# Cached keys turned in place by VectorE, scores on 32x32 tiles, and cached values in three pieces

**Profiler page.** The page is one execution under the profiler, slowest core; times in us unless marked ns, Lnnn a source line. Parts: engine busy times, 40 slices in busy tenths (PEclk is TensorE's granted clock), DMA queues, the critical chain, the costliest instruction groups (busy, mean ns, idle before and its releaser), DMA issues.

```text
span 1425.7 us, 22438 instructions
## 1 busy us (share of the span) xinstructions
PE 1378.7 (97%) x7953; PEld 578.8 (41%) x7954; DVE 519.8 (36%) x1162; ACT 243.6 (17%) x435; POOL 24.4 (2%) x45
## 2 busy tenths in 40 slices
PE   5999999999999999999999999999999999999996
PEld 2655666665443333333333333333333333333332
DVE  2211356554683232333233332323332332323325
ACT  0001334443021111111111111111111111111111
POOL 0000000000030000000000000000000000000000
PEclk9999999999999999999999999999999999999998
DMA  9949548999939899999999999999999999998981
GB/s 357 370 183 349 201 162 319 415 425 384 349 138 359 359 421 414 425 427 423 425 426 427 427 372 372 414 425 426 427 424 425 428 426 427 423 425 325 419 345 37
DMA packets 62917, 524.78 MB, mean 368 GB/s; under 512 B 8732, under 2 KB 10325, under 8 KB 22762
## 3 DMA queue, kind: packets, MB, share of 16 engines
q1 hardware_dynamic: 58896, 517.61, 88.5%
q0 software_dynamic: 2160, 5.96, 1.2%
q10 hardware_dynamic: 1834, 0.84, 0.3%
HBM read 520.92 MB, written 3.46 MB: 368 GB/s over the span
## 4 chain that ended last, share of the span: by engine, by line
PE 81%; DMA 11%; issue 4%; DVE 2%; SPq 1%; ACT 0%; ACTq 0%; DVEq 0%; POOLq 0%
PE ps L1882 29%; PE ps L1962 14%; PE ps L1373 6%; DMA arena<-in_w_up 6%; PE ps L1820 5%; DMA arena<-in_cache_v 4%; PE ps L1436 3%; PE ps L1774 3%; PE ps L1664 3%; PE ps L1874 2%; PE ps L1606 2%; PE ps L1433 2%; PE ps L1778 2%; PE ps L1892 2%; DMA arena<-by_distance 1%
## 5 line engine op out<-in xcount | busy, mean ns | idle before, releaser
L1882 PE MATMUL ps<-arena 128*64 128x512 f32 x2048 | 453.0, 599 | 3.3 <-DMA arena<-in_w_up 3.3
L1882 PEld LDWEIGHTS ps<-arena 128*64 128x64 f32 x2048 | 144.6, 138 | 309.3 <-issue 300.9
L1962 PE MATMUL ps<-arena 128*64 128x512 f32 x1024 | 226.8, 595 | 0.1
L1373 PE MATMUL ps<-arena 128*128 128x128 f32 (+4 forms) x1071 | 149.6, 280 | 19.9 <-DVE arena L793 11.2
L1293 DVE TENSOR_SCALAR arena<-ps 128x512 f32<-128x512 f32 (+1 forms) x35 | 24.2, 691 | 369.9 <-PE ps L1882 308.3
L1373 PEld LDWEIGHTS ps<-arena 128*128 128x128 f32 (+4 forms) x1071 | 114.7, 142 | 84.1 <-issue 48.9
L1962 PEld LDWEIGHTS ps<-arena 128*64 128x64 f32 x1024 | 70.9, 137 | 150.1 <-issue 150.1
L736 ACT ACTIVATE arena<-arena 128x512 f32<-128x512 f32 (+1 forms) x35 | 22.1, 632 | 445.0 <-DVE arena L1293 445.0
L1228 DVE TENSOR_TENSOR arena<-arena,ps 128x512 f32<-128x512 f32 x32 | 22.1, 690 | 192.6 <-PE ps L1811 192.6
L1436 PE MATMUL ps<-arena 128*128 128x320 f32 x288 | 83.0, 440 | 1.8 <-DVE arena L821 1.8
L1820 PE MATMUL ps<-arena 64*128 64x512 f32 x288 | 79.7, 637 | 0.0
(11 more groups left out here) (271 smaller groups left out, 981.2 us busy)
## 6 DMA issues: line engine op xcount, KB each, us to landing
arena<-in_w_up SPq DMA_DIRECT2D x128, 2048.0 KB, 15.8
arena<-in_w_down SPq DMA_DIRECT2D x128, 1024.0 KB, 13.8
arena<-in_w_ada SPq DMA_DIRECT2D x12, 2048.0 KB, 17.5
arena<-in_cache_k SPq DMA_DIRECT2D x16, 1536.0 KB, 14.3
arena<-in_cache_v SPq DMA_DIRECT2D x16, 1536.0 KB, 9.5
arena<-in_w_in SPq DMA_DIRECT2D x6, 2048.0 KB, 21.9
arena<-in_cache_k SPq DMA_DIRECT2D x32, 192.0 KB, 12.8
arena<-in_cache_v SPq DMA_DIRECT2D x32, 192.0 KB, 10.7
```

Of the source, the lines that this page charges most:

```text
L1373: return nc.tensor.transpose(o, i, ident[0:n, 0:n])
L1882: ins = mm(bank(part)[64 * h:64 * h + 64], xe_t[:, 0, at:at + 64], up_w[:, k, FF * part + 512 * h:FF * part + 512 * h + 512], start=False, ...
L1962: ins = mm(bank(3)[64 * h:64 * h + 64], a_t[:, 0, at:at + 64], dn_w[:, kk, 512 * h:512 * h + 512], start=kk == 0, stop=kk == KC - 1)
```

**Old kernel.**

| | us |
|---|---|
| time, median of 3 runs | 1428.52 (1428.37 to 1430.8) |
| the profiled execution's own time | 1427.44 |
| its span in the profile | 1425.7 |
| TensorE busy | 1378.7 (97%) |
| VectorE busy | 519.8 (36%) |
| ScalarE busy | 243.6 (17%) |
| transfers over the span | 368 GB/s |

**Task.**

```python
BRANCHES = ((128, 1), (512, 4), (2048, 16))      # (w, d): query t reads t, t-d, ..., t-w

def dilated_attention_sample(q, k_new, v_new, cache_k, cache_v, rel_bias):
    kc = jnp.concatenate([cache_k, k_new.astype(cache_k.dtype)], axis=1)
    vc = jnp.concatenate([cache_v, v_new.astype(cache_v.dtype)], axis=1)
    for w, d in BRANCHES:
        nj = w // d
        j = jnp.arange(nj + 1)
        idx = n_past + jnp.arange(n_new)[:, None] - j[None, :] * d
        kg = kc[:, jnp.maximum(idx, 0)]
        vg = vc[:, jnp.maximum(idx, 0)]
        bias = rel_bias[t5_bucket(j * d)]
        logits = jnp.einsum('bthe,btjhe->bhtj', q, kg).astype(jnp.float32) * scale
        logits = logits + jnp.transpose(bias).astype(jnp.float32)[None, :, None, :]
        p, s, lse = softmax_stats(logits, valid[None, None])
        o = jnp.einsum('bhtj,btjhe->bthe', p, vg.astype(jnp.float32)) / ...
    return merge_branches(outs, lses)

def hybrid_layer(...):
    u = x * (1 + scale1) + shift1
    q, k, v, gb, gc, h = jnp.split(u @ w_in, SPLITS, axis=-1)
    o = dilated_attention_prompt(q, k, v, rel_bias)  # or dilated_attention_sample
    ...
    mix = jnp.concatenate([attn, conv], axis=-1) @ w_o
    x = layer_norm(DEEPNORM_ALPHA * x + (1 + gate1) * mix, ln1_g, ln1_b)
    ffn = moe(u2, ...)                               # top 4 of 32 experts
```

**Modification.** The keys get two buffers. VectorE transposes each 32x32 block of a buffer in place, so that of each block of 128 rows the 32 partitions 32a to 32a+31 hold 32 features of 32 keys. The buffer of batch b is loaded with batch b+2 when the scores of b are done, and turned within the work on b. TensorE no longer turns keys. The queries are first repeated on the four partition groups (`q_rep`) and laid into `q_wide`, 24 groups of 32 features with 32 columns each, of which 8 are not zero. The scores are 96 products of 32x32 tiles, four row groups into four PSUM banks, three column groups in each, 320 columns wide. The maximum is then found in four pieces. The cached values are released and loaded in three pieces, with a semaphore each. The inverse roots of the prompt's norm are taken after batch 6, no longer after batch 0.

```diff
-        k_sb = view(KX, KB, DA)
         VX = KX + KB * DA
         v_sb = view(VX, KB, DA)
         KTX = VX + KB * DA
-        kt_sb = view(KTX, AC, NCACHE)
-        MX = KTX + AC * NCACHE
-        assert MX <= 24576
+        k_buf = [view(KX, KB, DA), view(KTX, KB, DA)]
+        MX = KTX + KB * DA
+        FG = DA // 32
+        q_wide = view(MX, FG, 32)
+        assert MX + FG * 32 <= 24576
...
+        q_rep = view(P, FG, NTOK - SEQ)
...
 
-            def load_all(cache, sb, b, done):
-                load_low(cache, sb, b, 0, done)
-                load_low(cache, sb, b, 1, done)
-                load_high(cache, sb, b, done)
-
             sp.wait_ge(*used(len(RING) - SLOTS + 1))
-            load_low(ck, k_sb, slice(0, 1), 0, k_low_in[0])
-            load_low(ck, k_sb, slice(0, 1), 1, k_low_in[1])
-            load_high(ck, k_sb, slice(0, 1), k_high_in)
+
+            def load_keys(b):
+
+                par, which = b % 2, slice(b, b + 1)
+                load_low(ck, k_buf[par], which, 0, k_low_in[par][0])
+                load_low(ck, k_buf[par], which, 1, k_low_in[par][1])
+                load_high(ck, k_buf[par], which, k_high_in[par])
+
+            load_keys(0)
             sp.wait_ge(*used(len(RING) - SLOTS + 3))
             sp.wait_ge(proj_done, LATE + CC)
-            load_all(cv, v_sb, slice(0, 1), v_in)
+            for half in range(2):
+                load_low(cv, v_sb, slice(0, 1), half, v_low_in[half])
+            load_high(cv, v_sb, slice(0, 1), v_high_in)
...
 
-            def load_keys(cache, b, before):
-
+            def load_values(b, used):
                 for half in range(2):
-                    sp.wait_ge(kt_done, before * 18 + AC * half + AC)
-                    load_low(cache, k_sb, b, half, k_low_in[half])
-                sp.wait_ge(kt_done, before * 18 + 3 * AC)
-                load_high(cache, k_sb, b, k_high_in)
-
-            def load_values(b, used):
-                sp.wait_ge(v_used, used)
-                load_all(cv, v_sb, b, v_in)
-
-            load_keys(ck, slice(1, 2), 0)
+                    sp.wait_ge(v_used, used * 3 - 2 + half)
+                    load_low(cv, v_sb, b, half, v_low_in[half])
+                sp.wait_ge(v_used, used * 3)
+                load_high(cv, v_sb, b, v_high_in)
+
+            sp.wait_ge(proj_done, len(UNITS))
+            load_keys(1)
 
             sp.wait_ge(out_kv, 96)
             sp.wait_ge(sb_done, 1)
             sp.dma_start(wo_sb, wo_d).then_inc(wo_in, 16)
-            load_keys(ck, slice(2, 3), 1)
+            sp.wait_ge(s_done, 1)
+            load_keys(2)
             for b in range(1, NB - 1):
+                if b < NB - 2:
+                    sp.wait_ge(s_done, b + 1)
+                    load_keys(b + 2)
                 load_values(slice(b, b + 1), b)
-                if b < NB - 2:
-                    load_keys(ck, slice(b + 2, b + 3), b + 1)
...
+            act.wait_ge(vec_out, 64)
+            act.wait_ge(qr_done, 1)
+            for g in range(4):
+                ins = nc.scalar.copy(q_rep.rearrange("p (c g) t -> p g c t", g=4)[:, g],
+                                     bank(3 + g, 0, AC * 64).rearrange("p (c t) -> p c t", c=AC))
+            ins.then_inc(qr_ready, 1)
...
-            def act_batch(b, more):
+            def act_batch(b):
                 act.wait_ge(s_max, b + 2)
                 nc.scalar.activation(prob[0:96, :], prob[0:96, :], ACT.Exp, bias=st[0:96, 14:15],
                                      accum_out=st[0:96, 15:16]).then_inc(s_exp, 1)
-                if more:
-                    act_turned(0, b + 1)
-                    act_turned(1, b + 1)
-                    act_turned(2, b + 1)
                 act.wait_ge(st_done, b * 3 + 1)
                 nc.scalar.copy(pt_sb[:, 0:5, :], bank(5, 0, 480).rearrange("p (a b) -> p a b", a=5)).then_inc(st_act, 1)
 
             act_norm(0)
-            with act.Fori(0, NB - 1) as b:
-                act_batch(b, True)
-            act_batch(NB - 1, False)
+            with act.Fori(0, NB) as b:
+                act_batch(b)
...
+            def turn_keys(par, js):
+                part = k_buf[par][:, js, :].rearrange("p j d -> p (j d)")
+                return v_.transpose(part, part)
+
+            def turn_group(par, group, times):
+
+                dve.wait_ge(k_low_in[par][group] if group < 2 else k_high_in[par], times * (16 if group < 2 else 64))
+                turn_keys(par, slice(4 * group, min(4 * group + 4, KB))).then_inc(k_ready, 1)
...
-                for n in first_keys(s):
-                    if n % 2 == 0:
-                        dve_first_turned(n)
+                j = s - LAG
+                if 0 <= j < KB:
+                    if j % 4 == 0:
+                        dve.wait_ge(k_low_in[0][j // 4] if j < 8 else k_high_in[0], 16 if j < 8 else 64)
+                    ins = turn_keys(0, slice(j, j + 1))
+                    if j in (3, 7, KB - 1):
+                        ins.then_inc(k_ready, 1)
...
-            def queries(cols):
+            def queries(cols, own):
 
                 for par in range(2):
                     for half in range(2):
                         lo = 16 * par + 8 * half
                         ins = v_.tensor_copy(qbd[64 * half:64 * half + 64, par:AC:2, lo:lo + 8],
                                              q_t[64 * half:64 * half + 64, par:AC:2, cols])
+                wide = q_wide.rearrange("p (j m h) w -> p j m h w", j=3, m=4)
+                for m in range(4):
+                    ins = v_.tensor_copy(wide[:, :, m, :, 8 * m:8 * m + 8],
+                                         q_rep.rearrange("p (j m h) t -> p j m h t", j=3, m=4)[:, :, m, :, own])
                 ins.then_inc(qbd_ready, 1)
 
-            queries(slice(SEQ, SEQ + NS))
-
+            dve.wait_ge(qr_ready, 1)
+            queries(slice(SEQ, SEQ + NS), slice(0, NS))
+            turn_group(1, 0, 1)
...
             mean_squares(0)
+            turn_group(1, 1, 1)
+            turn_group(1, 2, 1)
...
-            def dve_batch(b, first, more):
+            def dve_batch(b, par, times, first, more, turns=True):
                 dve.wait_ge(s_done, b + 1)
 
                 at = b * -NS + SB - 64
-                v_.scalar_tensor_tensor(prob[0:96, NCACHE:NCACHE + 64], ps[0:96, NCACHE:NCACHE + 64], 1.0,
+                v_.scalar_tensor_tensor(prob[0:96, NCACHE:NCACHE + 64], bank(4, 0, 64)[0:96], 1.0,
                                         s_bias[0:96, bass.ds(at, 64)], ALU.mult, ALU.add)
-                V(v_.tensor_tensor_reduce(prob[0:96, 0:NCACHE], ps[0:96, 0:NCACHE], s_bias[0:96, 0:NCACHE], 1.0, -3e38,
-                                          ALU.add, ALU.max, st[0:96, 12:13]))
-                V(v_.tensor_reduce(st[0:96, 13:14], prob[0:96, NCACHE:NCACHE + 64], AX.X, ALU.max))
-                v_.tensor_scalar(st[0:96, 14:15], st[0:96, 12:13], st[0:96, 13:14], -1.0, ALU.max, ALU.mult
-                                 ).then_inc(s_max, 1)
-                if more and not first:
-                    queries(bass.ds(b * NS + SEQ + NS, NS))
+                blocks = [rows.rearrange("p (j a k) -> p j a k", a=4, k=32) for rows in
+                          (prob[0:96, 0:NCACHE], s_bias[0:96, 0:NCACHE])]
+                for a in range(4):
+                    ins = v_.tensor_tensor_reduce(blocks[0][:, :, a], bank(a, 0, 32 * KB)[0:96].rearrange("p (j k) -> p j k", k=32),
+                                            blocks[1][:, :, a], 1.0, -3e38, ALU.add, ALU.max, st[0:96, 18 + a:19 + a])
+                V(ins)
+                V(v_.tensor_reduce(st[0:96, 22:23], prob[0:96, NCACHE:NCACHE + 64], AX.X, ALU.max))
+                V(v_.tensor_reduce(st[0:96, 12:13], st[0:96, 18:23], AX.X, ALU.max))
+                v_.tensor_scalar(st[0:96, 14:15], st[0:96, 12:13], -1.0, None, ALU.mult).then_inc(s_max, 1)
+                if more:
+                    queries(bass.ds(b * NS + SEQ + NS, NS), bass.ds(b * NS + NS, NS))
                 if not first:
                     mask_output(b - 1)
-                if more:
-                    dve_turned(0, b + 1)
-                if not first:
                     keep_output(b - 1)
-                if more:
-                    dve_turned(1, b + 1)
-                    dve_turned(2, b + 1)
-                if first:
-                    queries(slice(SEQ + NS, SEQ + 2 * NS))
+                if turns:
+                    turn_group(par, 0, times)
                 dve.wait_ge(st_done, b * 3 + 2)
                 v_.tensor_copy(pt_sb[:, 5:10, :], bank(6, 0, 480).rearrange("p (a b) -> p a b", a=5)).then_inc(st_dve, 1)
                 dve.wait_ge(st_done, b * 3 + 3)
                 v_.tensor_copy(pt_sb[0:64, KB, :], bank(7, 256, 352)[0:64]).then_inc(st_dve, 1)
+                if turns:
+                    turn_group(par, 1, times)
+                    turn_group(par, 2, times)
                 dve.wait_ge(s_exp, b + 1)
                 V(v_.reciprocal(st[0:96, 17:18], st[0:96, 15:16]))
```

(83 more changed lines are left out.)

**Estimate beforehand.** Transfers of cached keys and values were taken as the bound, 18.58 us a batch; some 10 of 13.6 us idle transfer time come back and shift everything behind: 1418.5 us, range 1411 to 1431; faster 0.74, same 0.07, slower 0.19.

**Outcome.** Run time stayed within half a per cent, down by 0.37%.

The changed kernel took 1422.8 us (median of 14 runs, 1418.5 to 1427.6) beside 1429.3 us of the kernel before: ratio 0.9963, 95% interval 0.9951 to 0.9975. It is faster by 0.37%, about 5.3 us (the medians differ by 6.5 us), where 10 us were forecast. The profile after is that of the fastest of the 14 runs.

The account below looks back on a forecast made before the run.

Parts of the forecast that it names:

- the credit for idle transfers: Between 190 and 250 us 13.6 us of transfer time lie unused; two key buffers bring some 10 us back.
- everything behind shifts by what came back, and whole: All work behind the 190 to 250 us stretch comes earlier by the some 10 us won there.
- took the tail for TensorE's: At the end of the cached attention TensorE sets the time, so pieces of values gain little more.
- priced at 4.6 us: A batch's scores, 192 records of 320 columns, take 4.6 us if twelve tiles run together.
- Taking its key turns away can't shorten that period: TensorE is busy 19.88 of 20 us, but transfers set the 18.58 us between waits for values; removing turns gains nothing there.
- Pieces of values gain little: Cached values released and loaded in pieces gain little beyond the shift, since the tail is TensorE's.
- The strongest rival, row groups one after another: Scores take 18.2 us, a batch over 22.8; seven batches lose 29 us against 10 won: about 1448 us; slower 0.19.
- 0.23 us for 256 columns alone: Cost of one 256-column product alone, from sixty value records taking 4.55 us, three tiles wide; basis for pricing the scores.
- VectorE fits: VectorE's turns, 10.4 us a batch, replace about 5 us of evictions: some 15 of the 18.58 us period.
- the 1.35 of the evictions: VectorE's turns of 7680 elements a batch priced at its eviction rate, 691 ns for 512: 10.4 us.

**Why the forecast had the direction and missed the size.**

The main cause of the gain is that TensorE no longer turns the cached keys. The parts that go with this, keys asked for early and values in pieces, are needed for it to show. With 60 idle turns put back into the work on each of the first seven batches the kernel took 1437.8 us, 1.0064 of the kernel before: slower than before the change, and 15 us above the changed kernel. With the values loaded and awaited whole again it took 1440.3 us (1.0088), and with the keys of batch 2 asked for some 6 us later 1435.0 us (one run). Each undone alone costs more than the 5.3 us won, so their prices cannot be added, and the share of each in the gain is not shown.

The two profiles show where the gain stands. Counted from the first scores of the prompt's attention, the output projection begins 4.1 us earlier, and 3.6 of these are won ahead of the products of the bias table, at the end of the prompt's attention (up to 191.30 and 189.97 us both need 47.79 us). There the kernel before turned the sixty blocks of the first batch's keys in TensorE's chain (7.4 us of turns from 193.65 us on, a few others among them). The changed kernel has 2.8 us for repeating the queries in their place. From the bias table's products to the output both need nearly the same, 147.3 and 146.8 us. Lines of the chains, before and then after:

```profile
193.65 1.97 PE ps L1373 x16
...
204.19 1.93 PE ps L1576 x4
```

```profile
196.44 2.81 PE ps L1530 x32
```

The gain stayed at about half because the transfers' lead is not handed on at the end. Transfers moved 65.2 MB from 130 us to the wait for the values of batch 5, where they had moved 62.3. But keys now go ahead of the values, so the lead lay in keys that were ready early, and this wait ended where it had ended before (327.80 us before, 327.52 after; batches are counted from 0). The lead shows in the values of batch 6: the transfers before the output were done at 339.5 us, no longer at 346.3. TensorE was not ready for them. After the wait for the values of batch 5 it needs 18.56 us to the output projection: the rest of the products 3.5, the outputs' way through VectorE and the probabilities' turns 2.6, scores 7.4, all products of batch 6 5.0. With seven eighths of the last scores left out the output began 3.7 us earlier, behind a transfer.

- The step that failed first is the credit for idle transfers. Of the 13.6 us of idle transfer time between 190 and 250 us 10 were to come back, and 3.6 to stay in the waits for the bias table and the first two scores. 6.8 came back and 6.8 stayed: 4.0 ahead of the first scores and 2.8 after them, where the next keys wait for scores to end. Delay there is dear: with the keys of batch 2 asked for some 6 us later they land later, VectorE turns them (8.5 us a batch) and only then takes the maximum of batch 1, and the output began 7.8 us later.
- The second: that everything behind shifts by what came back, and whole. The waits for the values did not shift, as said, and the forecast took the tail for TensorE's and kept it as long as it was; but the last scores are part of it. They were priced at 4.6 us and took 6.8.
- "Taking its key turns away can't shorten that period" was right for the period (18.6 us from one wait's end to the next before, 18.5 to 18.6 after) and wrong as a judgement of the part: the turns stood ahead of the first batch, in the first batches and behind the last long wait, where no transfer hides them. The forecast put this at nothing, and most of the gain by the count above stands there. That its direction came true is in part luck.
- "Pieces of values gain little" failed by far: without them the output began 16.6 us later.
- The strongest rival, row groups one after another with 18.2 us a batch, did not come. 192 records took 4.94 us at the high clock. The forecast's 0.23 us for 256 columns alone, itself an estimate from products three tiles wide, makes 0.285 us for 320 columns and 54.7 us for all; that is about 11 side by side. The Trainium skill, "TensorE: Matmul & The Clock Gate", section "Measured speedup vs the span model", has 10.6 times for sixteen such tiles and 6.32 for nine; the trace agrees that row and column groups run together, and by this estimate twelve tiles gain more here.
- VectorE fits, as forecast: 14.47 of 20 us in the middle of the stage (13.4 in a period of 18.51) where 15 were expected. The 15 mix a figure per 20 us with others per batch; per batch they come to 14.3. A turn takes 1.09 us for 1000 elements, not the 1.35 of the evictions.

A second term that the forecast did not have is the clock. It was 1.00 throughout the stage before. After, with waits of 1.77 us for values and 0.3 to 0.6 us for VectorE just ahead, it stands at the lower level in part of the last scores. TensorE in windows of 1 us after (us, busy (x instructions), PEclk, DMA share, GB/s):

```profile
334.00:335.00 1.00, 1.00 (x33) 0.50 1.07 393
...
338.00:339.00 1.00, 1.00 (x60) 1.00 0.30 123
```

33 records in a microsecond at 0.50 and 60 at 1.00: the same scores took 4.94 us in batch 4, at 1.00, and 6.87 us in batch 7, so the clock lengthened the last ones by 1.9 us. In the run with 60 idle turns a batch put back TensorE worked without a pause ahead of the last scores, the clock was 1.00, and they took 4.94 us again. Its window of all engines (PE, PEld, DVE, ACT, POOL, PEclk, DMA share, GB/s):

```profile
330.00:350.00 20.00, 19.18 (x390) 14.89 (x374) 10.48 (x30) 3.35 (x4) 0.00 (x0) 1.00 0.68 262
```

What a steady clock would be worth in the whole time is not shown: a run with idle products ahead of the waits for values added more TensorE work than it saved (1.0031 of the kernel before), and its last scores still ran in part at the lower level.

**What to carry to other kernels.**

A period bound by transfers says little about the first and the last rounds: there the same work stands in the open, and a change of the loop is won or lost there. Follow the chain from the last wait to the end of the stage, with the new work in it, before a lead of the transfers is counted as time. Where a buffer is read in one go and refilled, ask what fills the queue between its last reader and its reload; here the output began 16.6 us later without the three pieces, and 9.9 of these arose behind the wait for the values of batch 5.

**What the hardware showed beyond the forecast.**

In the first round of scores TensorE stopped for over 2 us, with nothing to wait for that the profile shows. The timeline of the changed kernel:

```profile
211.45 4.72 PE L1550 MATMUL ps<-arena 32*32 32x320 f32 x183
...
218.47 0.74 PE L1550 MATMUL ps<-arena 32*32 32x320 f32 x9 [2.29 <-issue]
```

It came in all seven kernels with these scores, at nearly the same place (2.16 to 2.50 us), and made the first scores 7.8 us instead of 4.9. The scores of a batch are 192 loads of weights and 192 products. The Trainium skill, "Runtime: NRT & Kernel Launch", section "Instruction fetch mechanics", says that crossing a block of code costs one request, mostly hidden. In the changed kernel one packet of the queue for instructions moved between 215 and 216.2 us, just ahead of the stop. Whether the loading of code is the cause was not tried.
